# The router of a mixture-of-experts layer: factors per token alone, both token halves side by side, and the down bias inside the first spread

### What is the reference?

```python
def moe_ffn(h, w_router, b_router, w1, b1, w2, b2):
    logits = (hf @ w_router + b_router).astype(jnp.float32)      # 256 tokens x 32 experts
    top_val, top_idx = lax.top_k(logits, TOP_K)                  # TOP_K = 4
    gates = jax.nn.softmax(top_val, axis=-1)
    ...
    def expert_block(args):
        e, tok, g = args
        xb = hf[tok]
        gu = xb @ w1[e] + b1[e]
        gate = jnp.minimum(gu[:, :D_FF_2], SWIGLU_LIMIT)
        up = jnp.clip(gu[:, D_FF_2:], -SWIGLU_LIMIT, SWIGLU_LIMIT)
        act = (up + 1.0) * gate * jax.nn.sigmoid(SWIGLU_ALPHA * gate)
        return (act @ w2[e] + b2[e]) * g[:, None]
    ...
```

### What was edited?

The reduction that makes the norm's factors drops the 256 columns that hold the factors along the free axis, and keeps two columns, one per half of the tokens; it now stands between the two halves of the router's matmuls. The router's bias has a bank of its own ahead of them. VectorE takes both halves of the tokens through each step of the choice side by side, and does its clears while it waits for the root. ScalarE does one copy of turned tokens, then the two exponentials, then the other three copies. The down bias is loaded into the buffer of results, and the turned gates are copied into the spread matrix, so that the first pair's spread adds the down bias where it had added zeros; the separate matmuls go, and four one-column matmuls open the banks. In every pair the spread now follows the first chunk's matmuls and no longer precedes them.

```diff
--- before.py
+++ after.py
@@ -435,9 +435,10 @@
 
         POOLED, POOL_B = TR[:, 0:4 * T], EX[:, 0:4 * T]
 
-        LOGIT, LOGIT_B, TOP4 = O[:, 0:72], O[:, 100:136], O[:, 80:96]
+        LOGIT, LOGIT_B, TOP4 = O[:, 0:72], [O[:, 900 + 40 * t:936 + 40 * t] for t in range(2)], O[:, 80:96]
+        TOP_OF = [ST[:, 32 + 8 * t:40 + 8 * t] for t in range(2)]
         GATE_TOK, GATE_EXP, CHOSEN, PLACE = O[:, 160:224], O[:, 224:288], O[:, 288:352], O[:, 352:416]
-        GATE_T, ROUTER_BIAS = O[0:E, 512:768], O[:, 420:420 + E]
+        ROUTER_BIAS = O[:, 420:420 + E]
         TOP8, ZERO, IDX_W = ST[:, 32:40], ST[:, 56:58], ST[:, 40:56]
         H_TOK = R
 
@@ -447,8 +448,8 @@
         XG, HID = K[:, 0:KT * PAIR], K[:, KT * PAIR:2 * KT * PAIR]
         UPS_T = [V[:, 1024 * i:1024 * i + 512] for i in range(2)]
         SIG_T = [V[:, 1024 * i + 512:1024 * i + 768] for i in range(2)]
-        Y_TOK, SPREAD = SQ[:, 0:D], SQ[:, D + 4 * PAIR:D + 4 * PAIR + T]
-        PICK, PICK_G = SQ[:, D:D + 2 * PAIR], SQ[:, D + 2 * PAIR:D + 4 * PAIR]
+        Y_TOK, SPREAD = SQ[:, D:2 * D], SQ[:, 4 * PAIR:4 * PAIR + T]
+        PICK, PICK_G = SQ[:, 0:2 * PAIR], SQ[:, 2 * PAIR:4 * PAIR]
 
 
 
@@ -618,9 +619,11 @@
 
                 b = ring_bank((name, 0))
                 pe.wait_ge(sem("squares_summed"), LATE[name] + 1)
-                mm(PS[b][:, 0:T], ones, tile(SQ, 0), True, False, True)
+                if name != "n_moe":
+                    mm(PS[b][:, 0:T], ones, tile(SQ, 0), True, False, True)
                 for t in range(2):
-                    ins = mm(PS[b][:, T + t:T + t + 1], SQ[:, t * P:(t + 1) * P], ones[:, 0:1], False, True, True)
+                    ins = mm(PS[b][:, T + t:T + t + 1], SQ[:, t * P:(t + 1) * P], ones[:, 0:1],
+                             name == "n_moe" and t == 0, True, True)
                 ins.then_inc(banks.filled[b], 1)
 
             def first_sums(name):
@@ -943,14 +946,20 @@
             memory("b2", "n_memq2", "n_memkv2", 2, 2, False)
 
             begin_norm("n_moe")
+            b = ring_bank("router_bias")
+            for half_ in range(2):
+                ins = mm(PS[b][:, half_ * 16:half_ * 16 + 16], ones[0:1, :], S("b_router", half_ * 16, half_ * 16 + 16)[0:1, :],
+                         True, True)
+            ins.then_inc(banks.filled[b], 1)
             norm_done(pe, "n_moe")
             b = ring_bank("router")
             for t in range(2):
                 for k in range(KT):
-                    mm(PS[b][:, t * E:(t + 1) * E], h[k][:, t * P:(t + 1) * P], S("w_router", k * E, (k + 1) * E),
-                       k == 0, k == KT - 1)
-            mm(PS[b][:, 2 * E:3 * E], ones[0:1, :], S("b_router")[0:1, :], True, True).then_inc(banks.filled[b], 1)
-            late_sums("n_moe")
+                    ins = mm(PS[b][:, t * E:(t + 1) * E], h[k][:, t * P:(t + 1) * P], S("w_router", k * E, (k + 1) * E),
+                             k == 0, k == KT - 1)
+                if t == 0:
+                    late_sums("n_moe")
+            ins.then_inc(banks.filled[b], 1)
 
             for t in range(2):
                 for u in range(2):
@@ -958,6 +967,10 @@
                     for q in range(4):
                         ins = pe.transpose(PS[b][:, q * P:(q + 1) * P], h[4 * u + q][:, t * P:(t + 1) * P], ident)
                     ins.then_inc(banks.filled[b], 1)
+
+            for i in range(4):
+                b = banks.begin(pe, ("moe", i), 4 + i)
+                mm(PS[b][:, 0:1], ones, ZERO[:, 0:1], True, False, True)
 
             pe.wait_ge(sem("chosen"), 2)
             b = ring_bank("places")
@@ -974,11 +987,6 @@
             banks.wait_emptied(pe, "gates_turned")
             pe.wait_ge(sem("b_down_loaded"), 16)
 
-            for i in range(4):
-                banks.begin(pe, ("moe", i), 4 + i)
-            for m in range(KT):
-                mm(PS[4 + m // 2][:, (m % 2) * T:(m % 2 + 1) * T], V[0:E, m * P:(m + 1) * P], GATE_T,
-                   m % 2 == 0, False, True)
             assert chunk[0] == MOE_FIRST and not pending[0]
             first_lots.base[:] = banks.fills[0:4]
             first_lots.loaded_base[:] = [sum(1 for c in range(MOE_FIRST) if c % SLOTS == s) for s in range(SLOTS)] + [0]
@@ -1030,7 +1038,6 @@
 
                 begin(MULTIPLIED[0])
                 begin(MULTIPLIED[1])
-                spread()
                 for fill in GATHERED:
                     L.wait_emptied(pe, i, fill)
 
@@ -1056,6 +1063,8 @@
                     ins.then_inc(L.filled[MULTIPLIED[c][0]], 1)
                     if c:
                         turn(c - 1)
+                    else:
+                        spread()
 
                 ps = [begin(fill) for fill in RESULT]
                 for c in range(2):
@@ -1268,7 +1277,8 @@
 
                 n = NORMS[name]
                 b = banks.wait_filled(act, (name, 0))
-                act.activation(RSTD[:, :], PS[b][:, 0:T + 2], ACT.Sqrt, bias=n["eps"],
+                cols = slice(T if name == "n_moe" else 0, T if name == "n_memkv2" else T + 2)
+                act.activation(n.get("factors", RSTD)[:, cols], PS[b][:, cols], ACT.Sqrt, bias=n["eps"],
                                scale=n["inv"]).then_inc(banks.emptied[b], 1)
 
             def first_root(name):
@@ -1464,14 +1474,18 @@
             squares_only("n_moe", x_ready("mem2_o"))
             late_root("n_moe")
             token_factors("n_moe")
-            for t in range(2):
-                for u in range(2):
-                    copy_scaled(("h_tok", t, u), H_TOK[:, t * D + u * 512:t * D + (u + 1) * 512], TOKEN_FACTOR[t])
+
+            def h_tokens(t, u):
+                copy_scaled(("h_tok", t, u), H_TOK[:, t * D + u * 512:t * D + (u + 1) * 512], TOKEN_FACTOR[t])
+
+            h_tokens(0, 0)
             for t in range(2):
                 act.wait_ge(sem("router_max"), t + 1)
                 act.activation(GATE_EXP[:, t * E:(t + 1) * E], LOGIT[:, t * 36:t * 36 + E], ACT.Exp,
                                bias=ST[:, 20 + t:21 + t]).then_inc(sem("router_exp"), 1)
-            copy("gates_turned", GATE_T, lambda b: PS[b][0:E, 0:T])
+            for t, u in ((0, 1), (1, 0), (1, 1)):
+                h_tokens(t, u)
+            copy("gates_turned", SPREAD[0:E, :], lambda b: PS[b][0:E, 0:T])
             act.wait_ge(sem("counted"), 1)
 
             def pair(i, L):
@@ -1595,7 +1609,7 @@
                 for i in range(4):
                     add_part(name, i, scale)
 
-            def late_norm(name, x_part):
+            def late_norm(name, x_part, meanwhile=lambda: None):
 
                 n = NORMS[name]
 
@@ -1621,8 +1635,10 @@
                                              op0=ALU.mult, op1=ALU.add).then_inc(sem("squares_summed"), 1)
                 else:
                     dve.tensor_tensor(tile(SQ, 0), tile(SQ, 0), tile(SQ, 1), ALU.add).then_inc(sem("squares_summed"), 1)
+                meanwhile()
                 banks.wait_emptied(dve, (name, 0))
-                dve.reciprocal(RSTD[:, :], RSTD[:, :]).then_inc(sem("factors"), 1)
+                cols = slice(T if name == "n_moe" else 0, T + 2)
+                dve.reciprocal(RSTD[:, cols], RSTD[:, cols]).then_inc(sem("factors"), 1)
                 dve.wait_ge(sem("factors"), LATE[name] + 1)
 
             def first_norm(name):
@@ -1887,34 +1903,51 @@
             norm_out("n_pool")
             norm_out("n_sb")
             memory("b2", "n_memq2", "n_memkv2", False, x_added_part("w_out2"))
-            late_norm("n_moe", x_added_part("mem2_o"))
+            def router_begin():
+
+                dve.memset(Y_TOK, 0.0).then_inc(sem("spread_cleared"), 1)
+                link(dve.memset(SPREAD, 0.0))
+                dve.memset(LOGIT, -3e38)
+                link(dve.memset(TOP4, -3e38))
+                b = banks.wait_filled(dve, "router_bias")
+                dve.tensor_copy(ROUTER_BIAS, PS[b][:, 0:E]).then_inc(banks.emptied[b], 1)
+                banks.wait_emptied(dve, "router_bias")
+
+            late_norm("n_moe", x_added_part("mem2_o"), router_begin)
 
             b = banks.wait_filled(dve, "router")
-            dve.memset(LOGIT, -3e38)
-            dve.tensor_copy(ROUTER_BIAS, PS[b][:, 2 * E:3 * E])
-            link(dve.memset(TOP4, -3e38))
+            logits = [LOGIT[:, t * 36:(t + 1) * 36] for t in range(2)]
+            chosen = [CHOSEN[:, t * E:(t + 1) * E] for t in range(2)]
+            gates = [GATE_TOK[:, t * E:(t + 1) * E] for t in range(2)]
             for t in range(2):
-                lg = LOGIT[:, t * 36:(t + 1) * 36]
-                ins = dve.scalar_tensor_tensor(out=lg[:, 0:E], in0=PS[b][:, t * E:(t + 1) * E], scalar=TOKEN_FACTOR[t],
+                ins = dve.scalar_tensor_tensor(out=logits[t][:, 0:E], in0=PS[b][:, t * E:(t + 1) * E], scalar=TOKEN_FACTOR[t],
                                                in1=ROUTER_BIAS, op0=ALU.mult, op1=ALU.add)
             ins.then_inc(banks.emptied[b], 1)
             banks.wait_emptied(dve, "router")
```

(46 more changed lines are left out.)

### What did one profiled run look like?

One profiled execution on the slowest core, in us unless ns is written; L12 is line 12 of the kernel. 1 busy time (PEld: TensorE's weight loads), 2 busy tenths in 40 slices (PEclk: granted clock), 3 DMA queues, 4 the chain that ended last, 5 costly groups with the idle time before them and its releaser, 6 DMA issues.

```text
span 3296.5 us, 34429 instructions
## 1 busy us (share of the span) xinstructions
PE 3085.8 (94%) x14210; PEld 2206.8 (67%) x14210; DVE 797.2 (24%) x1777; ACT 509.5 (15%) x1005; POOL 12.0 (0%) x20
## 2 busy tenths in 40 slices
PE   7999999799899898999988999968999999988999
PEld 5788888586543333433333888757788888856887
DVE  1131431421211111111111311454310110444210
ACT  2120210311111111111111100132200100132100
POOL 0000000000000000000000000000000000000000
PEclk9999999899899999999998999989999999999999
DMA  7324444233599999999999344412344444513341
GB/s 279 128 103 153 147 150 163 77 115 128 206 429 428 428 428 429 428 429 428 429 429 423 128 153 180 156 61 90 123 151 151 162 153 153 204 60 132 128 153 64
DMA packets 52073, 721.96 MB, mean 219 GB/s; under 512 B 5676, under 2 KB 5676, under 8 KB 8320
## 3 DMA queue, kind: packets, MB, share of 16 engines
q1 hardware_dynamic: 48672, 705.73, 53.6%
q0 software_dynamic: 3296, 14.69, 1.2%
HBM read 719.28 MB, written 1.12 MB: 219 GB/s over the span
## 4 chain that ended last, share of the span: by engine, by line
PE 77%; DMA 16%; DVE 4%; ACT 2%; issue 1%; SPq 0%; ACTq 0%; POOL 0%; DVEq 0%; POOLq 0%
PE ps L511 64%; DMA sb_a<-stream 9%; DMA sb_weights<-stream 8%; PE ps L1050 5%; PE ps L1072 4%; PE ps L992 2%; PE ps L1027 2%; DVE sb_squares L1580 1%; PE ps L726 1%; DVE sb_softmax_stats L1696 0%; ACT sb_tr L1222 0%; ACT sb_squares L1289 0%; ACT sb_o L1222 0%; ACT sb_ex L1289 0%; DVE sb_k L1582 0%
## 5 line engine op out<-in xcount | busy, mean ns | idle before, releaser
L511 PE MATMUL ps<-sb_h,sb_weights 128*128 128x256 f32 x5200 | 1137.1, 380 | 20.3 <-DMA sb_weights<-stream 17.6
L511 PEld LDWEIGHTS ps<-sb_h,sb_weights 128*128 128x128 f32 x5200 | 988.6, 191 | 159.6 <-issue 21.7
L1050 PE MATMUL ps<-sb_weights,sb_k 128*64 128x512 f32 x1792 | 461.8, 609 | 28.7 <-DMA sb_weights<-stream 25.3
L511 PE MATMUL ps<-sb_a,sb_weights 128*128 128x256 f32 x1888 | 410.1, 380 | 3.2 <-DVE sb_a L1803 3.2
L511 PEld LDWEIGHTS ps<-sb_a,sb_weights 128*128 128x128 f32 x1888 | 359.7, 191 | 52.7 <-DVE sb_a L1803 3.6
L1050 PEld LDWEIGHTS ps<-sb_weights,sb_k 128*64 128x64 f32 x1792 | 144.0, 140 | 315.2 <-issue 280.6
L1072 PE MATMUL ps<-sb_weights,sb_k 128*64 128x512 f32 x768 | 240.0, 619 | 52.4 <-DMA sb_a<-stream 28.8
L511 PE MATMUL ps<-sb_o,sb_weights 128*128 128x256 f32 x1024 | 234.1, 392 | 14.6 <-DVE sb_o L1582 11.0
L511 PEld LDWEIGHTS ps<-sb_o,sb_weights 128*128 128x128 f32 x1024 | 201.3, 197 | 46.6 <-issue 12.1
L1955 DVE TENSOR_TENSOR sb_v<-ps,sb_small 128x256 f32<-128x256 f32 x128 | 48.3, 419 | 664.1 <-PE ps L1017 664.1
L1072 PEld LDWEIGHTS ps<-sb_weights,sb_k 128*64 128x64 f32 x768 | 73.2, 142 | 195.9 <-issue 195.9
(11 more groups left out here) (258 smaller groups left out, 1955.9 us busy)
## 6 DMA issues: line engine op xcount, KB each, us to landing
sb_weights<-stream SPq DMA_DIRECT2D x303, 2048.0 KB, 12.4
sb_a<-stream SPq DMA_DIRECT2D x32, 2048.0 KB, 18.3
sb_a<-tables POOLq DMA_DIRECT2D x2, 2048.0 KB, 18.3
sb_o<-mem POOLq DMA_DIRECT2D x3, 1024.0 KB, 11.3
sb_a<-tables POOLq DMA_DIRECT2D x2, 1536.0 KB, 15.1
sb_a<-tables POOLq DMA_DIRECT2D x2, 1024.0 KB, 10.5
sb_small<-small SPq DMA_DIRECT2D x1, 1390.0 KB, 9.1
sb_x<-x SPq DMA_DIRECT2D x1, 1024.0 KB, 4.8
```

Source lines behind the costliest of these rows:

```text
L511: ins = pe.matmul(out, lhsT, rhs, start=start, stop=stop, skip_group_check=skip)
L1050: ins = pe.matmul(ps[own[e], :], XG[:, k * PAIR + e * LOT:k * PAIR + (e + 1) * LOT], w[e][:, k * 512:(k + 1) * 512], start=k == 0, stop=k ...
```

### How fast was the old version?

| what | value |
|---|---|
| median of 3 runs | 3289.86 us (3289.67 to 3295.41) |
| the profiled execution: time, span | 3298.31 us, 3296.5 us |
| busy share of TensorE matmul, VectorE, ScalarE | 94%, 24%, 15% |
| chain that ended last: TensorE, DMA, VectorE, ScalarE | 77%, 16%, 4%, 2% |
| DMA in the slices of the experts | 428 to 429 GB/s |
| router and opening of the experts: first router matmul, first expert weight matmul | 831.27 us, 868.36 us |
| chunk loads: last one ahead of the experts issued, next one issued | 832.22 us, 875.47 us |
| ScalarE's copy of half the gathered tokens (L1480) | 0.60 us |

### What was expected?

Transfers at 428 GB/s bound the experts, after a hole until the first slot release. Gains of 6, 6 and 3 us sum to 15, less 2 to 3 for the clock: 12.5 us, giving 3277 us, between 3271 and 3283.

### Did it help?

Run time stayed within half a per cent, down by 0.42%.

| what | before | changed |
|---|---|---|
| median of 7 runs each (lowest to highest) | 3297.91 us (3289.67 to 3299.07) | 3281.95 us (3276.05 to 3284.91) |
| ratio to before | | 0.9958, 95% interval 0.9947 to 0.9968 |
| the profiled execution: time, span | 3298.31, 3296.5 us | 3281.92, 3280.1 us |

The ratio is a gain of 13.9 us (10.6 to 17.5, as 0.0042, 0.0032 and 0.0053 of 3297.91); the two medians lie 16.0 us apart, inside that range. Between the two profiled executions it is 16.4 us.

What follows compares the result with a forecast made beforehand.

Steps and rivals of the forecast that it cites:

- the mechanism: Ahead of the experts: bringing the first slot release forward brings the chunk stream's restart and the rest forward one for one.
- the clock: At the first expert matmuls, beginning near 853 us: TensorE still at the low clock level, so 2 to 3 us off.
- the router's new order: In the router: earlier factors without the 256 wide columns and exponentials after one copy; turned gates about 6 us earlier.
- the bias matmuls: Ahead of the first expert pair: 7.19 us of matmuls go, which had hidden about 1 us of picking; 6 us net.
- the moved spread: First pair: the 3.62 us spread moves behind the first chunk, leaving ScalarE's 0.60 us copy bare; 3 us net.
- The way to no gain: All 16 pairs: bare copy costs 0.7 us each, stream runs dry, 11 us given back, near 3288 us; same 0.09.

### Why the prediction had the mechanism right, and took the clock off wrongly

**The main cause.** The gain is the earlier restart of the stream of expert weights, and it is kept to the end. Before the change no chunk of them (2 MB each) moved from 844 to 875.5 us, as all slots were full until TensorE had used up the first chunk of the experts and released its slot; after it the first release came at 860.2 us. From 876 to 1760 us the DMA share is 1.01 at 428 to 429 GB/s in all six traces (the two kernels and four variants), so the delay can hardly be made up: the last spread, the matmul that puts the experts' results back onto tokens, starts 929.3 to 931.4 us after the restart, while the restart itself lies anywhere from 860.2 to 875.5 us. The cause is shown by the run in which the restart alone was held back by 11.4 us and TensorE's work was left as it was: the experts ended 10.5 us later, the kernel's median rose from 3281.95 to 3293.17 us, and its ratio to the kernel before from 0.9958 to 0.9983.

The Trainium skill ("DMA: Bandwidth & Descriptors", "Where 436 GB/s comes from") puts the ceiling of the 16 SBUF ports at 435 GB/s; the 428 GB/s of these traces agree with it. The same section gives about 358 GB/s per core for HBM, as half of a stack's 716 GB/s, and calls that side the binding one from HBM to SBUF; this kernel, on one core, drew 428 GB/s from its stream in HBM, so here the measurement decides.

**The shortened chain, by its parts.** The prediction gave the router's new order 6 us, the bias matmuls 6 us net and the moved spread 3 us net, 15 us in all. Undone one at a time, they move the restart by 6.8, 5.4 and 2.3 us, counted from the first router matmul, 14.5 us in all; together they move it by 16.0 us (44.20 less 28.23). The restart itself moved by 15.3 us, as the router began 0.7 us later in the changed kernel's trace. The spread's share was smaller than said in the main because the wait for ScalarE's copy of half the gathered tokens, which the spread had covered, is 1.09 us bare and not the 0.6 us of the copy alone: TensorE also waits between the copy's end and its own start (852.63 to 853.09 us).

The 1.5 us that the three parts leave over are found by setting the kernel before beside the run with the router's old order put back. The rows are the matmuls that turn the gates and the gather, the matmul that collects the tokens of two experts. Before:

```profile
851.59 0.61 PE L972 MATMUL ps<-sb_const,sb_o 128*32 128x128 f32 x2
...
859.79 5.18 PE L1027 MATMUL ps<-sb_squares,sb_r 128*128 128x128 f32 x32
```

With the router's old order put back into the changed kernel:

```profile
850.81 0.61 PE L982 MATMUL ps<-sb_const,sb_o 128*32 128x128 f32 x2
...
853.04 5.21 PE L1032 MATMUL ps<-sb_squares,sb_r 128*128 128x128 f32 x32 [1.62 <-DVE sb_squares L1950]
```

From the first router matmul to the gates it was 20.32 us before and is 19.41 us here: 0.9 us that this run did not put back, of which the router's own two bias passes, 0.63 us between the logits and the sums before, are the larger part. From the gates to the gather it was 8.20 and is 2.23 us: so the passes of the down bias cost 6.0 us behind the old router, where the clock stood at 0.50 throughout, and not the 5.4 us behind the new one. These 0.9 and 0.6 us make up the 1.5.

Part of the router's 6.8 us is ScalarE's order: the exponentials with their table load of 1.28 us stood behind four copies, at 847.19 us, and stand behind one, at 842.24 us. How large a part isn't shown, as no run moved the copies alone. The Trainium skill ("ScalarE: Activation LUTs", "What ACT_TABLE_LOAD costs") gives about 1283 ns for a load and about 1380 ns of draining with it; the trace agrees on the load, but the exponential starts 0.02 us after it ends (840.94 + 1.28 = 842.22), so the second part isn't seen on this chain.

**The step that failed: the clock.** The prediction took off 2 to 3 us because the expert matmuls would begin near 853 us with the clock still at its low level (1.2 of 2.4 GHz), reading from the kernel before that full speed came some 10 us after TensorE took up unbroken work. They did begin at 853.09 us, but at full clock: their first 32 passes took 7.09 us, about half of the 13.95 us that 64 took before at full clock. So the term of 2 to 3 us came out at 0. One-microsecond windows show the level fall and return (TensorE's busy share is the number behind the length, the granted clock the third from the end). The changed kernel:

```profile
842.00:843.00 1.00, 1.00 (x8) 1.00 (x6) 0.13 (x2) 0.99 (x4) 0.00 (x0) 0.57 1.07 459
845.00:846.00 1.00, 0.00 (x0) 0.00 (x0) 0.64 (x5) 0.53 (x2) 0.00 (x0) 1.00 0.00 0
846.00:847.00 1.00, 0.20 (x1) 0.20 (x2) 1.00 (x6) 1.00 (x1) 0.00 (x0) 0.63 0.00 0
849.00:850.00 1.00, 1.00 (x8) 1.00 (x8) 0.00 (x0) 0.00 (x0) 0.00 (x0) 0.66 0.00 0
850.00:851.00 1.00, 1.00 (x11) 1.00 (x11) 0.00 (x0) 0.60 (x1) 0.00 (x0) 1.00 0.00 0
```

The kernel before:

```profile
862.00:863.00 1.00, 1.00 (x8) 1.00 (x7) 0.00 (x0) 0.00 (x0) 0.00 (x0) 0.68 0.00 0
```

In the changed kernel the clock came back near 842.9 us in the router, 10.9 us after TensorE had taken up unbroken work at 831.94; it fell near 846.3 in the idle stretch that began at 845.0, and was back near 849.7 us, 2.9 us into the gather, which lasts 5.2 us. So the 10 us of one stretch did not hold for the next. The kernel before shows the same once it is read from the gather and not from the bias matmuls: the gather starts at 859.79 us, and the clock was back near 862.6. With the router's old order put back, gaps and all, full clock was there at 856.0 us, again 2.9 us into the gather, and the first 32 expert passes took the same 7.09 us; in the runs with the restart held back and with the spread put back it was 2.9 us into the gather too. With the bias passes put back it came later, near 853.4 us and 5.6 us into the gather, which then took 6.51 us, but still ahead of the first expert matmul at 855.40. What stands ahead of the expert matmuls in every version is the gather, and the clock came back within it each time. Before and after the change the gather cost nearly the same (5.18 and 5.19 us), so nothing had to be taken off. Why the level rises when it does stays open.

So the restart moved by 16.0 us where 12.5 were forecast: 2.5 us of the difference are the clock, and 1.0 us is what the parts brought above 15.

**The base.** The forecast of 3277 us was counted from a median of three runs of the kernel before, 3289.86 us, while its profiled execution had taken 3298.31 us. Over seven runs the median of before is 3297.91 us. A gain of 16 us from there gives 3282 us, and 3281.95 us was measured. So two misses met: the gain was too small by 3.5 us, and the base too low by 8 us. That the measured time still lies inside the forecast's 3271 to 3283 us is in part luck: 12.5 us taken from the seven-run median would have given 3285.4 us.

**The way to no gain.** The prediction's rival was that a copy left bare in each pair of experts would starve the stream. The copy is bare in fifteen later pairs, at up to 1.1 us each and 16.6 us in all, but the stream never ran dry: the DMA share stays 1.01, and TensorE's waits for chunks are 13.1 us shorter than with the spread put back ahead of the first expert matmuls of each pair. With that old place the experts also took 930.7 us from the restart, against 930.2.

### What carries over to other kernels?

Where a stage is bound by a stream of transfers, look for the last moment at which the stream stands still ahead of it. Here what came off the chain that leads to the first released buffer came off the end almost one for one (15.3 us at the restart and 15.75 at the end of the experts; 11.4 and 10.5 when the restart alone was held back), and a wait of 16.6 us laid bare later cost next to nothing, as TensorE waited for data there anyway. Move work that the first release doesn't need behind it. When the clock is part of a forecast, look at the window in which it rose and ask which work that stood ahead of it still will; don't carry a delay from one busy stretch to another (10.9 us in the router and 2.9 us in the gather of one execution here).

### What did the runs show of the hardware that was not expected?

TensorE can be busy for nine microseconds and more at half its clock: in the changed kernel it was busy without a break from 831.94 us, and the granted clock was 0.50 from 833 to 842 us. In the kernel before 7.19 us of bias matmuls on 32 rows also ran at 0.50 throughout, and with these passes put back into the changed kernel the clock fell near 843.2 us while they ran, though TensorE had stood idle for only 0.27 and 0.46 us just before them, and was back near 853.4 us, within the gather.

The executions of one kernel scatter by 7 to 11 us here, and the traces show part of it behind the experts, where no edit reaches: from the last spread of the experts to the end of the span it is 1489.7 to 1494.9 us in the six traces. What makes that difference stays open. Differences of 2 us were therefore read from events of the trace and not from times.
